# A two-layer streaming encoder step on one core: gains moved into the weights of layer two, low parts of weights on VectorE, residual products drawn into the last attention step

**Trace summary.** The page is one execution under the profiler, slowest core; times in us unless marked ns, Lnnn a source line. Parts: engine busy times, 40 slices in busy tenths (PEclk is TensorE's granted clock), DMA queues, the critical chain, the costliest instruction groups (busy, mean ns, idle before and its releaser), DMA issues.

```text
span 833.7 us, 13594 instructions
## 1 busy us (share of the span) xinstructions
PE 778.6 (93%) x4623; PEld 662.9 (80%) x4623; DVE 452.3 (54%) x1025; ACT 348.5 (42%) x886; POOL 311.7 (37%) x262
## 2 busy tenths in 40 slices
PE   5689999999999999978999889999999999999996
PEld 4688898979898889846878877999777787876785
DVE  6556666675767585873145432214766655656222
ACT  6444434443444443451168343323445343446211
POOL 5344353434444343560213445442534243443100
PEclk9899999999999999979999999999999999999999
DMA  7630303030303030313023242231201002030211
GB/s 220 155 103 26 110 27 109 26 111 25 109 25 109 25 109 25 103 47 136 26 83 94 93 148 92 67 117 32 70 23 45 24 26 77 26 96 6 108 50 57
DMA packets 68082, 61.68 MB, mean 74 GB/s; under 512 B 7144, under 2 KB 55040, under 8 KB 68032
## 3 DMA queue, kind: packets, MB, share of 16 engines
q1 hardware_dynamic: 68032, 61.04, 23.8%
HBM read 50.85 MB, written 10.17 MB: 73 GB/s over the span
## 4 chain that ended last, share of the span: by engine, by line
PE 59%; issue 14%; DVE 11%; POOL 9%; ACT 3%; DMA 2%; SPq 2%; POOLq 0%; DVEq 0%; ACTq 0%
PE bank L417 13%; PE bank L419 12%; PE bank L418 12%; POOL wlo L1487 4%; DVE stay L1766 4%; POOL rstd L1550 3%; PE bank L1012 2%; PE bank L1014 2%; PE bank L1013 2%; PE bank L996 2%; PE bank L968 2%; PE bank L966 2%; PE bank L710 1%; PE bank L688 1%; PE bank L946 1%
## 5 line engine op out<-in xcount | busy, mean ns | idle before, releaser
L1487 POOL TENSOR_TENSOR wlo<-raw,whi 128x1024 fp32r<-128x1024 f32 (+3 forms) x80 | 190.7, 2391 | 119.5 <-ACT whi L1099 119.4
L417 PE MATMUL bank<-whi,hthi 128*128 128x384 f32 (+1 forms) x360 | 130.2, 362 | 3.2 <-DVE wlo L1701 2.6
L419 PE MATMUL bank<-whi,htlo 128*128 128x384 f32 (+1 forms) x360 | 126.2, 351 | 0.0
L418 PE MATMUL bank<-wlo,hthi 128*128 128x384 f32 (+1 forms) x360 | 126.1, 350 | 0.0
L1099 ACT ACTIVATE whi<-raw 128x1024 fp32r<-128x1024 f32 (+3 forms) x84 | 82.6, 1007 | 33.5 <-PE bank L419 29.7
L1766 DVE TENSOR_TENSOR_SCAN stay<-stay 128x512 f32<-128x512 f32 (+4 forms) x72 | 78.2, 1086 | 11.8 <-ACT stay L1194 11.8
L1550 POOL TENSOR_TENSOR rstd<-msq,neg_half 128x4 f32<-128x4 f32 x40 | 40.3, 1008 | 105.8 <-DVE msq L1733 104.9
L417 PEld LDWEIGHTS bank<-whi,hthi 128*128 128x128 f32 x360 | 69.6, 193 | 9.1 <-issue 7.4
L417 PE MATMUL bank<-hthi,whi 128*128 128x272 f32 x256 | 75.0, 293 | 0.0
L419 PE MATMUL bank<-hthi,wlo 128*128 128x272 f32 x256 | 73.6, 287 | 0.0
L418 PE MATMUL bank<-htlo,whi 128*128 128x272 f32 x256 | 73.5, 287 | 0.0
(11 more groups left out here) (198 smaller groups left out, 1690.3 us busy)
## 6 DMA issues: line engine op xcount, KB each, us to landing
raw<-in_w_in_a SPq DMA_DIRECT2D x64, 256.0 KB, 3.1
raw<-in_w_in_b SPq DMA_DIRECT2D x24, 256.0 KB, 3.7
raw<-in_w_o_a SPq DMA_DIRECT2D x16, 256.0 KB, 2.8
raw<-in_w_kv_b SPq DMA_DIRECT2D x16, 256.0 KB, 3.1
raw<-in_w_o_b SPq DMA_DIRECT2D x16, 256.0 KB, 3.0
raw<-in_w_q_b SPq DMA_DIRECT2D x16, 192.0 KB, 2.4
x_in<-in_x_prompt SPq DMA_DIRECT2D x4, 512.0 KB, 5.0
out<-qkn SPq DMA_DIRECT2D x8, 256.0 KB, 2.4
```

The lines of the kernel that those rows point to most:

```text
L417: eng.matmul(dst, st[0], mv[0], start=(k == 0), stop=False)
L418: eng.matmul(dst, st[0], mv[1], start=False, stop=False)
L419: mm = eng.matmul(dst, st[1], mv[0], start=False, stop=(k == n - 1))
L1487: nc.gpsimd.tensor_tensor(wlo[slot][:, c], raw[:, c], whi[slot][:, c].bitcast(F32), ALU.subtract).then_inc(s_lo, 1)
```

**Timings so far.**

- median of 3 runs: 838.37 us (836.5 to 839.04)
- profiled execution: 835.96 us
- its span, first to last instruction: 833.7 us
- TensorE (PE) busy: 778.6 us, 93%
- weight loads (PEld), VectorE (DVE), ScalarE (ACT), GpSimd (POOL) busy: 662.9, 452.3, 348.5, 311.7 us

**Computes.**

```python
# layer one: stick-breaking attention, 16 heads of 64
h = rms_norm(x, g_pre_a)
q, k, v, gate = split(h @ w_in_a, 4)
o = sb_attend(rms_norm(q, g_q_a), rms_norm(k, g_k_a), v)
x = x + (silu(gate) * o) @ w_o_a
# layer two: latent attention, 8 heads of 128 (+ 64 rotary)
a = rms_norm(x, g_kv) @ w_kv_a
latent, kpe = rms_norm(a[:512], g_kv_a), rope(rms_norm(a[512:], g_kpe))
proj = rms_norm(x, g_pre_b) @ w_in_b
qa, gate = rms_norm(proj[:512], g_qa), proj[512:]
o = mla_attend(norms and rope of qa @ w_q_b, latent @ w_kv_b, kpe)
x = x + (silu(gate) * o) @ w_o_b
y = rms_norm(x, g_final)
```

**Patch.** Four things.

1. The gains g_kv and g_pre_b are multiplied into the weights of G_LAT to G_GATE + 1 when these are split: `split_gained` on ScalarE and `gained_lo` on VectorE do a piece as two instructions, one for each slice of 128 rows, with the gain as a scale per partition. The turned input has no gain, one copy `ht` is left, read by all of layer two's projections; `x2_hi` and `x2_lo` become one instruction for half a tile.
2. All low parts from group 1 on are done by VectorE (`weight_lo`, `gained_lo`, `plain_lo`), at the W items of the lists and between the other VectorE work of the latent and the gates. VectorE waits there for ScalarE's high part, and at a first piece for the slot's last reader. GpSimd keeps the powers and `out_lo`.
3. The last step of layer one has a list of its own, `LAST_A`, with items E: slices 0 to 6 of the residual products of the first three tiles. The order of the first five residuals becomes `FIRST`, the banks `RES`.
4. SP loads G_GATE and the row of g_qa ahead of the output transfers of the latent.

```diff
+EARLY = 3
+FIRST = [1, 2, 3, 4, 0]
+LAST_A = [("S", 0), ("S", 1), ("W", 0), ("E", 0), ("T", 0), ("S", 2), ("E", 1), ("W", 1), ("W", 2), ("T", 1),
+          ("O", 0), ("S", 3), ("E", 2), ("T", 2), ("S", 4), ("W", 3), ("E", 3), ("O", 1), ("T", 3), ("S", 5),
+          ("E", 4), ("T", 4), ("S", 6), ("E", 5), ("O", 2), ("T", 5), ("S", 7), ("E", 6), ("T", 6), ("S", 8),
+          ("E", 7), ("T", 7), ("E", 8), ("T", 8), ("O", 3), ("O", 4)]
+def early(e):
+    r, third = e // 3, e % 3
+    return [(r, k) for k in ((0, 1), (2, 3), (4, 5, 6))[third]]
+def order_a(ahead):
+    return STEP_A if ahead else LAST_A
...
-        LAB, QAB = [bank[2], bank[0], bank[1]], [bank[1], bank[0]]
+        RES = [bank[b] for b in (0, 1, 7, 2, 3, 0, 1, 2, 3, 0)]
+        RES_FREE = [0, 0, 0, 0, 0, 1, 2, 4, 5, 6]
+        LAB, QAB = [bank[2], bank[1], bank[0]], [bank[0], bank[1]]
...
             load_late(G_QA)
+            load_late(G_GATE)
+            sp.wait_ge(s_latn, TT)
+            sp.dma_start(g_lat[:, :], a["g_qa"].to_broadcast([P, KV])).then_inc(s_rows_q, 16)
             for i, t in enumerate(ORDER):
...
-            sp.wait_ge(s_latn, TT)
-            sp.dma_start(g_lat[:, :], a["g_qa"].to_broadcast([P, KV])).then_inc(s_rows_q, 16)
-            for g in range(G_GATE, G_OB + 2):
+            for g in range(G_GATE + 1, G_OB + 2):
                 load_late(g)
...
+            def residual(n, ks):
+                nh, tile = n // TT, ORDER[FIRST[n] if n < TT else n - TT]
+                for k in ks:
+                    if k == 0:
+                        weights(G_OA + nh)
...
+                        if RES_FREE[n]:
+                            pe.wait_ge(s_x2sum, RES_FREE[n])
+                    if n <= EARLY:
+                        pe.wait_ge(s_ghi, k + 1)
+                        pe.wait_ge(s_glo, k + 1)
...
+                        elif what == "E":
+                            for r, k in early(n):
+                                residual(r, [k])
...
             pe.wait_ge(s_stay, UA * NP)
+            residual(EARLY, range(KD - 1))
+            for n in range(EARLY + 1):
+                residual(n, [KD - 1])
+            for n in range(EARLY + 1, TT):
+                residual(n, range(KD))
             for i in range(TT):
-                residual(i, 0)
-            for i in range(TT):
-                residual(i, 1)
+                residual(TT + i, range(KD))
                 if i:
                     turn_x2(i - 1)
...
-                    ([acol(gt[m], k, ORDER[i]) for m in range(2)], [wcol(G_LAT, m, k, 0, LA, LA) for m in range(2)])
+                    ([acol(ht[m], k, ORDER[i]) for m in range(2)], [wcol(G_LAT, m, k, 0, LA, LA) for m in range(2)])
...
+            def split_gained(g, j):
+                n = COLS[g] // KD
+                act.wait_ge(s_raw[j], raw_count(g))
+                for k in (2 * j, 2 * j + 1):
+                    c = slice(k * n, (k + 1) * n)
+                    last = nc.scalar.activation(whi[g % 2][:, c], raw[:, c], ACT.Copy, scale=gain_of(g, k))
+                last.then_inc(s_hi, 1)
...
-                    for k in range(KD // 2):
-                        K = j * KD // 2 + k
-                        src = bank[4 + 2 * (i % 2) + j][:, k * P:k * P + n]
-                        for m, dst in ((1, gt[0]), (2, ht[0])):
-                            last = nc.scalar.activation(dst[:, K * TOK + t * P:K * TOK + t * P + n], src, ACT.Copy,
-                                                        scale=g_col[:, m, K:K + 1])
-                    last.then_inc(s_ct_hi, 1)
+                    src = bank[4 + 2 * (i % 2) + j][:, :].rearrange("p (k c) -> p k c", c=P)[:, :, 0:n]
+                    nc.scalar.activation(half_of(ht[0], j, t, n), src, ACT.Copy).then_inc(s_ct_hi, 1)
...
-                    elif what == "W":
-                        if n == 0 and not (isinstance(p, int) and p < 0):
-                            sem, count = last_reader(p + 2)
-                            pool.wait_ge(sem, count)
-                        split_piece(p + 2, n, par, KD * 512)
...
+            def weight_lo(g, j, slot):
+                c = slice(j * KD * 512 // PIECES, (j + 1) * KD * 512 // PIECES)
+                dve.wait_ge(s_hi, PIECES * g + j + 1)
+                v.tensor_tensor(wlo[slot][:, c], raw[:, c], whi[slot][:, c].bitcast(F32),
+                                ALU.subtract).then_inc(s_lo, 1)
...
+                    if what == "W":
+                        if n == 0 and not (isinstance(p, int) and p < 0):
+                            sem, count = last_reader(p + 2)
+                            dve.wait_ge(sem, count)
+                        weight_lo(p + 2, n, par)
...
+            def gained_lo(g, j):
...
+                for k in (2 * j, 2 * j + 1):
+                    c = slice(k * n, (k + 1) * n)
+                    last = v.scalar_tensor_tensor(out=wlo[g % 2][:, c], in0=raw[:, c], scalar=gain_of(g, k),
+                                                  in1=whi[g % 2][:, c].bitcast(F32), op0=ALU.mult, op1=ALU.subtract)
+                last.then_inc(s_lo, 1)
...
+                    src = bank[4 + 2 * (i % 2) + j][:, :].rearrange("p (k c) -> p k c", c=P)[:, :, 0:n]
+                    v.tensor_tensor(half_of(ht[1], j, t, n), src, half_of(ht[0], j, t, n).bitcast(F32),
+                                    ALU.subtract).then_inc(s_ct_lo, 1)
...
+            for i in FIRST:
+                add_x(i, 0)
+            dve.wait_ge(s_gcol, 1)
+            for j in range(PIECES):
+                gained_lo(G_LAT, j)
             for i in range(TT):
                 add_x(i, 1)
                 if i:
                     x2_lo(i - 1)
+            for j in range(PIECES):
+                gained_lo(G_KPE, j)
             x2_lo(TT - 1)
...
+                if i > 1:
+                    gained_lo(G_QA, i - 2)
...
                 if i:
                     lat_lo(i - 1)
+            gained_lo(G_QA, 3)
             lat_lo(TT - 1)
...
+                if t < PIECES:
+                    gained_lo(G_GATE, t)
...
+                if 1 < n < 2 + PIECES:
+                    gained_lo(G_GATE + 1, n - 2)
...
+                if NH <= n < NH + PIECES:
+                    plain_lo(G_D, n - NH)
...
+                    elif what == "W":
+                        g = p + G_D + 2
+                        if n == 0:
+                            sem, count = last_reader_d(p)
+                            dve.wait_ge(sem, count)
+                        plain_lo(g, n)
```

More of the change, by code:

```diff
@@ L712, in out_a @@
                 mm.then_inc(s_av, 1)
+            def residual(n, ks):
[3 more added lines that the diff above has]
+                        weights(G_OA + nh)
+                        if n < EARLY:
+                            pe.wait_ge(s_zeros_b, 2)
+                            pe.wait_ge(s_dve_c, CA * NP)
+                            pe.wait_ge(s_xev, XA * NP)
+                        if RES_FREE[n]:
[3 more added lines that the diff above has]
+                        pe.wait_ge(s_glo, k + 1)
+                    st = [acol(gt[0], k, tile), acol(gt[1], k, tile)]
+                    mv = [wcol(G_OA + nh, m, k, 0, 512, 512) for m in range(2)]
+                    pe.matmul(RES[n][:, :], st[0], mv[0], start=(k == 0), stop=False)
+                    pe.matmul(RES[n][:, :], st[0], mv[1], start=False, stop=False)
+                    mm = pe.matmul(RES[n][:, :], st[1], mv[0], start=False, stop=(k == KD - 1))
+                if ks[-1] == KD - 1:
+                    mm.then_inc(s_yprod, 1)
             def step_a(p, par, att=True, ahead=True):
-                for what, n in STEP_A:
+                for what, n in order_a(ahead):
                     if what in AHEAD:
@@ L1085, in gt_pair, with gain_of, half_of @@
             return t[:, bass.ds(p * TOK, TOK)]
+        def gain_of(g, k):
+            return g_col[:, 1 if g <= G_KPE else 2, k:k + 1]
+        def half_of(t, j, tile, n):
+            return t[:, 0:KD * TOK].rearrange("p (k c) -> p k c", c=TOK)[:, j * KD // 2:(j + 1) * KD // 2,
+                                                                         tile * P:tile * P + n]
         def turned(t, tile, n, k=KL, width=LT * P):
```

94 lines of the change are left out of this document (26 added, 68 removed).

**Effect.** New time over old: 0.9743, so faster.

The changed kernel takes 815.7 us (median of 4 runs, 815.21 to 816.54) against 837.43 us for the kernel before (4 runs, 835.22 to 839.04): a ratio of 0.9743 with a 95% interval of 0.9717 to 0.977. It is faster, inside the range of 814 to 834, and 9.0 us faster than the forecast of 824.7.

A forecast was written before the change was run, and what follows sets the result against it. TensorE, 93% busy, bounds the kernel, so only its idle time and clock can change. Terms summed to −13.7 us: 822.3 on the profiled execution, plus 2.41 gives 824.7 on the median; range 814 to 834.

The forecast's parts named there:

- the rival's "kept out for as long": From layer two's first projections on, 20 VectorE pieces delay norms, scalings or GpSimd powers, 1.9 us each, up to 853; chance 0.04.
- The last step of layer one: Residual products drawn forward fill TensorE's idle time and restore its clock there: −11.0 us, bounds −12.5 and −5.
- The three steps of layer two: Attention steps where VectorE's queue gets new waits for ScalarE and the pieces: +8.5 us, bounds +4 and +19.3.
- W1: Weight piece before unit 4's scaling in a layer-two step: TensorE waits 1.75 us, 2.0 where pieces have 1024 columns.
- W3: Weight piece before unit 8's maximum in a layer-two step: unit 8's turn comes 1.0 us later.
- W0 and W2: The other two weight pieces of a layer-two step: several us until what is behind them is asked for, cost 0.
- The rival with hidden pieces: In layer two ScalarE's high parts come earlier, so pieces end before they are missed: 816.2 us; chance 0.12.
- the seven steps: Layer one's steps before its last: two `wgt` waits each, behind stretched VectorE work, shrink; −0.8 a step, −5.6 us in all.
- turns of layer two's input: ScalarE's 16 small activations a tile stand ahead of the next `xn`; with two left all idle time goes: −2.2 us.
- The bound of −5: Latent, forecast −1.4 us: the far bound, if both waits go with the clock they cost, 1.8 for each.
- The wait for `qn`: First projections of layer two's pairs: a norm beside a GpSimd piece makes TensorE wait; this goes, −0.9 us.
- The −0.6 for earlier gate weights: Latent: gate weights come earlier, so the 2.2 us wait for `latl` loses some, −0.6 us.

**Why the prediction was right, and where it was short.**

**The mechanism.** That GpSimd's pieces stretch VectorE's forms, and that this makes TensorE wait in layer one, was right and is shown by taking the pieces back: 296.84, 289.78, 296.91. The durations read from small forms by a rate per column held to a hundredth: 0.69 forecast and 0.693 measured, 1.22 and 1.219, 1.08 and 1.088. What is stretched is told apart by operands and order. In the kernel before, of the VectorE instructions that read only SBUF and met a low part of GpSimd, reductions and reciprocals left out, all 54 that began behind its start were stretched, and all 18 that began ahead of it were not. None was among the 60 that read a bank and began behind, nor among 19 reductions and reciprocals. So `qkn` (256 columns, two operands in SBUF) takes 0.836 in the mean before and 0.425 after, and `qkr`, which reads a bank, 0.424 in both. The 1.12 that the prediction took from a row is such a mean: a difference of 512 columns that meets a piece loses 2.0, one that does not loses nothing.

The other direction shows too, at a place that the sum did not have. In the latent of the changed kernel, GpSimd, VectorE and GpSimd again:

```profile
451.41 0.69 POOL L1626 TENSOR_TENSOR lat_r<-lat_ms,neg_half 128x2 f32<-128x2 f32 x1
...
454.31 1.40 DVE L1830 SCALAR_TENSOR_TENSOR wlo<-raw,g_col,whi 128x512 fp32r<-128x512 f32 x2
...
455.19 1.08 POOL L1626 TENSOR_TENSOR lat_r<-lat_ms,neg_half 128x2 f32<-128x2 f32 x1
```

The power operation that starts beside VectorE's piece ends 0.56 after it, at 1.08 and not 0.69; the small instruction ahead of it takes 0.62 and not 0.19. VectorE's next norm then waits 0.59 for that power operation, and TensorE's turn behind the norm 0.55, where the kernel before has no wait; that the one makes the other was not isolated. At the next tile two more take 0.46 and 0.57 for 0.19. So the rival's "kept out for as long" was right there, but small. Against it stands what the prediction argued: the 84 power operations of the attention steps keep their time in both kernels (128 x 4: 1.007 or 1.008). Four of them overlap a piece in the first projections; each began some 0.34 us ahead of it.

The page "SBUF — State Buffer" of the Trainium skill, section "SBUF: two separate sides", has VectorE and GpSimd share a pair of ports; where a VectorE instruction with two SBUF inputs meets one of GpSimd that reads SBUF, the one which starts first holds the pair for its whole instruction. The trace agrees in both directions (a difference of 0.69 took 2.69 behind a piece of GpSimd, a power operation of 0.69 took 1.08 behind one of VectorE), but not at those four places: there the piece that began second kept its 1.08 as well.

**The last step of layer one**: −10.85 for −11.0, and the working was right in its parts. The hole is filled by the products (−7.93 alone), and the clock comes back with it (0.92 to 1.00).

**The three steps of layer two**: +7.07 for +8.5, at the two places named, and at no other by more than 0.2. W1 costs 1.45, 1.46 and 1.69 (forecast 1.75, 1.75, 2.0), W3 0.81, 0.84 and 0.95 (forecast 1.0). The chain at W1, from the start of ScalarE's high part to the turn, took 2.51 us where the sum had 2.64, and TensorE came to its turn 0.16 later. W0 and W2 were covered, as said. None of the six waits brought the clock down (1.00), so nothing of the upper bound of 19.3 beyond the waits came. The rival with hidden pieces named 816.2, next to the measured 815.7, and is wrong all the same: the waits that it denies are there. Its time fits by luck, through the other gains.

**What was short.** The sum of −13.7 stands against 835.96 − 815.81 = −20.15. The difference of 6.45 (0.25 of it outside the span) is spread over six terms, each short by 0.6 to 1.5 us, and some 60% of it lies in four terms, of two kinds.

The first is that the sum took a wait at its listed idle time. In the seven steps the term was 0.39 + 0.43 = 0.82 a step; 1.0 was gained. The same two turns of the changed kernel:

```profile
294.56 0.55 PE L710 MATMUL bank<-ident,wgt 128*128 128x128 f32 x3
...
295.44 0.50 PE L710 MATMUL bank<-ident,wgt 128*128 128x128 f32 x3
```

They are 0.88 apart; before, 304.50 − 303.03 = 1.47. So the second wait cost 0.59 where the row says 0.43. Matmuls overlap their neighbours (the one before ends, by its row, after the next starts); after a wait they don't, and the lost overlap is in no bracket. Over the seven steps TensorE's idle time fell by 5.30, near the forecast 5.6, and its busy time by 1.76; in the turns of layer two's input by 2.22, as forecast, and 0.58.

The second is the clock, which the sum left out of the latent and the gates. Two stretches of the kernel before, behind its two waits for `latl`:

```profile
480.00:490.00 10.00, 9.83 (x52) 8.68 (x52) 4.83 (x11) 5.24 (x14) 5.98 (x7) 0.83 0.17 59
...
500.85:512.00 11.15, 11.15 (x46) 9.08 (x47) 2.70 (x4) 3.67 (x6) 5.65 (x7) 0.85 0.31 100
```

10 × 0.17 and 11.15 × 0.15 are 1.7 us each. In the changed kernel the same places run at 1.00, though waits of 1.75 and 1.44 are left there. In the latent the waits alone changed by −1.70 (3.45 to 1.75), +0.55 (the new one above), +0.62 (G_QA's last piece) and −0.71 (2.15 to 1.44), −1.24 in all for the forecast −1.4; the other −1.35 is busy time, at a clock of 1.00 for 0.97. The bound of −5 had the clock in it, but together with the whole of both waits; the value that was taken had none of it. The clock also fits the gates and first projections: −1.54 came, 1.49 of it busy time, but not by the reason given. The wait for `qn`, put at −0.9, went over into waits for `k2t` and `q2t` of 0.90 and 0.43 at the same turns; before, those turns waited 0.94 and 0.53.

**Steps that were wrong.** The turns of layer two's input gained 2.80 for 2.2, but "ScalarE's 16 small activations stand ahead of the next `xn`" is half of the cause; the other half is VectorE's 16 low parts, which close the ring. Runs gave back 1.07 of the 2.80; that the rest belongs to the longer ring of 8.10 rests on the trace of before alone. The −0.6 for earlier gate weights came in size (2.15 to 1.44), but not by that reason, since SP's order changes nothing; what shortened that wait was not isolated. The +0.8 for G_QA's last piece came as +0.62: 0.59 to 1.21. The start gained 3.07 for 2.1: the norm takes 0.74 and not 2.82, 2.08 less, and the rest is a stretch whose clock varies between runs.

The other 2.5 of the 9.0 us are no step of the kernel: the forecast was set on the median by adding the 2.41 by which the profiled execution lay under it, and the changed kernel's profiled execution lies 0.11 above its median.

**What to carry to other kernels.**

Work taken from a slow engine can give the fast one time back, when the slow one was stretching it; price it from unstretched forms of the same kind, a rate per column, and look at single instructions, since a mean hides which of them were stretched. Then ask what the moved work holds up on the engine that it left. But a piece that waits for another engine belongs in an in-order queue only where nothing due soon stands behind it: place, not duration, decided 7 us here, and moving the pieces behind the next scaling gave them back. Read a wait as its idle time and the overlap lost around it, and look for the ring of engines before naming one of them as the cause.

**What the runs showed of the hardware that was not expected.**

VectorE forms that read one tensor from SBUF were stretched beside GpSimd's pieces as well: the norm of `x_in` (32 x 1024, one tensor and one scalar per row) took 2.82 us and 0.74 without; the scaling of 4 mean squares 1.88 in the eight of 40 that met a piece, 0.17 in the others. Reductions were not: the sums of squares (`ssq`, 128 x 256) kept 0.41 beside a piece.

Beside GpSimd's pieces, which of the two began first decided. The scans of 512 columns that met a piece had all begun 0.05 to 0.36 us ahead of it and kept 1.21; those of 384 took 0.95 where they began ahead, and 2.03 to 3.06 in the seven cases where they began behind. VectorE's pieces hold up GpSimd too: small instructions behind one lost 0.43 and 0.39 us, then 0.27 and 0.38, at two tiles of the latent.

The granted clock did not follow from a wait's length. A figure between 0.5 and 1.00 is a mean of the two levels, 1.2 and 2.4 GHz, over the stretch. In the three steps of layer two, six waits of 0.8 to 1.7 us left it at 1.00; those of 3.45 and 2.15 in the latent of the kernel before were followed by stretches at 0.83 and 0.85. In the last step a wait of 1.58 in the changed kernel and one of 0.91 in the kernel before were each followed by ten us at 0.83, and the same wait of 0.91, with layer two's low parts back on GpSimd, was not.
